# Fourier matmuls moved into the steps of the first attention, three score banks, a reordered opening and four modulation blocks moved ahead

## The diff under test

The Fourier mix no longer stands between block 7 and the attention. Half of the channel tables is computed inside block 7, the other in step 0; `y` of the four groups goes into steps 1, 5, 9 and 13, and each group's output, in two halves, into the two steps that follow. All of it uses bank 1. The scores use banks 4, 5 and 0 in rotation by head instead of two pairs, so scores of step i wait for the first row maximum of step i-1, not for both of step i-2. The Fourier tables, `ff` and the mask now lie in the raw weight buffers 2 and 3, and weight blocks 9, 10 and 11 are loaded after the last row maximum. Modulation parts 6 to 9 lose their own buffers: they are loaded in the loop of the input blocks and their dots stand ahead of VectorE's head normalisation. In the opening, `x` is loaded ahead of the vectors, `w_in` block 0 behind the first modulation block, the sum of squares of `x` is taken on TensorE square by square, the square-root table is loaded early, and small matmuls (`keep_clock`) stand in the gaps.

```diff
-MOD_EARLY, MOD_MID = 6, 10
+MOD_EARLY = 10
-        S_BANKS = [(4, 5), (0, 1)]
+        S_BANKS = (4, 5, 0)
+        def s_bank(i, e):
+            return bank[S_BANKS[(2 * i + e) % 3]]
+        Y_STEP = {1: 0, 5: 1, 9: 2, 13: 3}
...
 # SyncE, opening
             sp.dma_start(con[:, 0:C_END], t["consts"]).then_inc(const_in, 16)
-            sp.dma_start(vec[:, 0:V_END], t["vecs"]).then_inc(const_in, 16)
-            sp.dma_start(bmod[:], t["b_mod"]).then_inc(const_in, 16)
             for i in range(2):
                 sp.dma_start(h[:, 4 * i:4 * i + 4, :], t["xT"][:, 4 * i:4 * i + 4, :]).then_inc(x_in[i], 16)
-            load(0, t["w_in"][0])
+            sp.dma_start(vec[:, 0:V_END], t["vecs"]).then_inc(vec_in, 16)
+            sp.dma_start(bmod[:], t["b_mod"]).then_inc(vec_in, 16)
             for i in range(8):
                 sp.dma_start(modf[:, i], t["w_modf"][i]).then_inc(modf_in[i], 16)
+                if i == 0:
+                    load(0, t["w_in"][0])
...
 # SyncE, behind the input blocks (in their loop: if 2 * b < MOD_EARLY: load_mod(2 * b), load_mod(2 * b + 1))
+            sp.wait_ge(split_hi, lows(6))
+            sp.wait_ge(split_lo, lows(6))
+            sp.dma_start(dftc[:], t["dftc"]).then_inc(dft_in, 16)
+            sp.dma_start(dfts[:], t["dfts"]).then_inc(dft_in, 16)
+            sp.wait_ge(split_hi, lows(7))
+            sp.wait_ge(split_lo, lows(7))
+            sp.dma_start(mask[:], t["mask"]).then_inc(tab_in, 16)
+            sp.wait_ge(smax, 2 * len(PAIRS))
+            load_mod(10)
+            load_mod(11)
+            sp.wait_ge(four_full, FG)
             load(9, t["w_out"][1])
-            for m in range(MOD_EARLY, MOD_MID):
-                load_mod(m)
...
 # TensorE, opening
             silu_rows()
-            keep_clock(22)
+            keep_clock(16)
             pe.wait_ge(csilp_ready, 1)
             sum_x()
             first_rows(0)
+            keep_clock(3)
+            first_columns(0)
             norm_spread("x")
-            first_columns(0)
+            keep_clock(6)
...
+            def channel_tables(i):
+                pe.wait_ge(cw_ready, i) if i else pe.wait_ge(w4_in, 32)
+                if i == 0:
+                    pe.wait_ge(bank_free[bank_of(6, 1)], used(6) + 1)
+                for g in (2 * i, 2 * i + 1):
+                    for a in range(2):
+                        last = pe.matmul(bank[1][...], cs[...], w4[:, g, :], start=True, stop=True)
+                last.then_inc(cw_full, 1)
...
-            fourier_y(0)
-            for g in range(FG):
-                if g < FG - 1:
-                    fourier_y(g + 1)
-                fourier_out(g)
+            def fourier_step(i):
+                if i == 0:
+                    channel_tables(1)
+                if i in Y_STEP:
+                    fourier_y(Y_STEP[i])
+                for part in range(2):
+                    if i - 1 - part in Y_STEP:
+                        fourier_out(Y_STEP[i - 1 - part], part)
             def scores(i):
                 hp, w = PAIRS[i]
                 if i == 0:
-                    pe.wait_ge(four_lo, 4)
...
                 elif i == 1:
-                    for half in range(2):
-                        pe.wait_ge(bank_free[bank_of(6, half)], used(6) + 1)
+                    pe.wait_ge(bank_free[bank_of(6, 0)], used(6) + 1)
+                    pe.wait_ge(smax, 1)
                 else:
-                    pe.wait_ge(smax, 2 * (i - 1))
+                    pe.wait_ge(smax, 2 * i - 1)
...
                 if 2 <= i < len(PAIRS) + 2:
                     turn(i - 2)
+                fourier_step(i)
...
 # VectorE
             for m in range(MOD_EARLY):
                 mod_dot(m)
             for b in range(3, 8):
                 for half in (-1, 0, 1):
                     if (b, half) in HN_AFTER:
                         hn_scale(HN_AFTER[b, half])
...
             for i in range(len(PAIRS) + 1):
                 if i < len(PAIRS):
                     row_max(i)
+                if i == 0:
+                    channel_copy(1)
                 if i >= 1:
                     normalise(i - 1)
+                if i - 3 in Y_STEP:
+                    four_low(Y_STEP[i - 3])
```

More of the change, by code:

```diff
@@ L55 @@
 EARLY = {"mlp0": 0, "mlp1": 1, "mix2": 2, "ffn": 3}
-COLUMNS = ("x", "ctx", "pool")
+COLUMNS = ("ctx", "pool")
 THIRD = {"mlp0": FIRST["mlp0"] + 2, "mlp1": FIRST["mlp1"] + 2, "mix2": FIRST["aq"] + 2, "ffn": FIRST["ffn"] + 2}
@@ L86, in build_program @@
         sqx = at("sqx", [P, KC, S], F32, 32 * KB)
[L87 to L88 removed]
+        RAW0 = o
         raw = at("raw", [P, RAW, KC, BC], F32, o); o += 32 * KB
@@ L121, in build_program @@
         tm = at("tm", [P, 2, 2, S], F32, A + 60 * KB)
-        cs = at("cs", [P, 2 * P], F32, A + 60 * KB)
-        w4 = at("w4", [P, FG, P], F32, A + 61 * KB)
+        cs = at("cs", [P, 2 * P], F32, A + 78 * KB)
+        w4 = at("w4", [P, FG, P], F32, A + 76 * KB)
         uch = at("uch", [P, KC, L], F32R, A + 72 * KB)
         ucl = at("ucl", [P, KC, L], F32R, A + 64 * KB)
-        dftc = at("dftc", [P, 2, S], F32, A + 64 * KB)
-        dfts = at("dfts", [P, 2, S], F32, A + 68 * KB)
-        ff = at("ff", [P, FG, 2, S // 2], F32, A + 72 * KB)
+        dftc = at("dftc", [P, 2, S], F32, RAW0 + 16 * KB)
+        dfts = at("dfts", [P, 2, S], F32, RAW0 + 20 * KB)
+        ff = at("ff", [P, 2, 2, S // 2], F32, RAW0 + 24 * KB)
         sc = at("sc", [P, 3, 2, S], F32, A + 68 * KB)
@@ L132, in build_program @@
         tt = at("tt", [P, 2, S], F32, A + 84 * KB)
-        ysb = at("ysb", [P, 2, 4, P], F32, A + 80 * KB)
-        cw = at("cw", [P, FG, 2 * P], F32, A + 84 * KB)
+        ysb = at("ysb", [P, 2, 4, P], F32, RAW0 + 12 * KB)
+        cw = at("cw", [P, FG, 2 * P], F32, RAW0 + 8 * KB)
         sqs0 = at("sqs0", [P, S], F32, A + 88 * KB)
         sqs1 = at("sqs1", [P, S], F32, A + 72 * KB)
-        mask = at("mask", [P, 3, 256], F32, A + 24 * KB)
+        mask = at("mask", [P, 3, 256], F32, RAW0 + 28 * KB)
         csilb = at("csilb", [P, D], F32, A + 88 * KB)
         rrow = at("rrow", [P, 2, P], F32, A + 74 * KB)
+        xrow = at("xrow", [P, 2, P], F32, A + 73 * KB)
         ah = at("ah", [P, KC, S], F32R, A)
@@ L203, in build_program @@
         bank_free = [sem(f"bank_free{i}") for i in range(4)]
-        c_in, const_in, x_in, ctx_in = sem("c_in"), sem("const_in"), [sem(f"x_in{i}") for i in range(2)], sem("ctx_in")
+        c_in, const_in, vec_in, x_in, ctx_in = sem("c_in"), sem("const_in"), sem("vec_in"), [sem(f"x_in{i}") for i in range(2)], sem("ctx_in")
         modf_in = [sem(f"modf_in{i}") for i in range(8)]
@@ L337, in norm_sqs, with norm_row @@
             return sqs0 if name == "ctx" else sqs1
+        def norm_row(name):
+            return xrow if name == "x" else rrow
         def norm_banks(name):
@@ L461, in _ @@
                     sp.wait_ge(ctx_full, 4)
-                    sp.dma_start(dftc[:], t["dftc"]).then_inc(dft_in, 16)
-                    sp.dma_start(dfts[:], t["dfts"]).then_inc(dft_in, 16)
-                    mod_summed(sp, MOD_EARLY - 1)
                     sp.dma_start(cs[:], t["cs"]).then_inc(w4_in, 16)
                     sp.dma_start(w4[:], t["w4"]).then_inc(w4_in, 16)
+                    mod_summed(sp, MOD_EARLY - 1)
                     for c in range(QC):
                         sp.dma_start(tab[c::QC], t["rpb"][:, :, QC - 1 - c:QC - 1 - c + 48]).then_inc(tab_in, 16)
-            load(9, t["w_out"][1])
-            for m in range(MOD_EARLY, MOD_MID):
-                load_mod(m)
[L472 to L478, removed]
+            sp.wait_ge(split_hi, lows(6))
[9 more added lines that the diff above has]
+            sp.wait_ge(four_full, FG)
+            load(9, t["w_out"][1])
+            load(10, t["w_out"][2])
+            load(11, t["w_out"][3])
+            load_mod(12)
+            load_mod(13)
             m0 = FIRST["mlp0"]
@@ L587, in root @@
                 act.wait_ge(sum_full, i + 1)
-                out, c = (rrow[:, 0, :], P) if name not in COLUMNS else (rc[:, 0, 0:n // P], n // P)
+                out, c = (norm_row(name)[:, 0, :], P) if name not in COLUMNS else (rc[:, 0, 0:n // P], n // P)
                 act.activation(out, norm_banks(name)[0][:, 0:c], ACT.Sqrt, bias=eps_col, scale=P / D).then_inc(root_ready, 1)
@@ L604, in _ @@
             act.activation(csil[:], craw[:], ACT.Silu).then_inc(csil_ready, 1)
-            act.wait_ge(const_in, 48)
+            act.wait_ge(const_in, 16)
+            act.activation(rc[:, 0, 0:1], eps_col, ACT.Sqrt)
             for k in range(KC):
@@ L621, in _ @@
             rows_out(0)
+            split(0)
             for k in range(KC):
@@ L682, in y_copy, with four_high @@
                     act.wait_ge(four_full, g - 1)
-                act.activation(ysb[:, g % 2], bank[6 + g % 2][:].rearrange("p (a n) -> p a n", a=4), ACT.Copy).then_inc(y_ready, 1)
-            y_copy(0)
-            for g in range(FG):
-                if g < FG - 1:
```

(151 more changed lines are left out.)

14 lines of the change are left out of this document (4 added, 10 removed).

## The computation

```
mod = silu(c) @ w_mod[0] + b_mod[0]                 # likewise for c_ctx; six parts, and six more of layer 1
u  = rms_norm(x) * (1 + sc1) + sh1                  # uc likewise from ctx
f, q, k, v = split(u @ w_in)                        # 4 x 512 columns
kc, vc     = split(uc @ w_in[:, 1024:])
q, k, kc   = rms_norm of each head of 64
mixed  = real(fft2(f in 4 groups of 128, ortho))    # over 512 tokens and 128 channels
o_four = einsum('bgnc,gcd->bngd', mixed, w_four)
p      = softmax([q k_win / 8 + bias | q kc / 8])   # 8 heads, 8 x 16 windows
o_na   = p_win v_win + p_ctx vc
h = x + g1 * (concat(o_four, o_na) @ w_out)         # then the MLP, and all of layer 1 and block two
```

## The kernel as it stood

| | us |
|---|---|
| median of three executions (lowest, highest) | 1969.67 (1962.75, 1970.55) |
| profiled execution, its time | 1971.28 |
| its span | 1969.5 |
| TensorE busy | 1932.1 (98%) |
| VectorE busy | 967.1 (49%) |
| mean granted TensorE clock | 0.993 |
| TensorE, its longest wait for another engine between 60 and 330 us | 2.2 |
| one attention step, from the scores at 207.83 to those at 210.94 | 3.11 |
| one dot instruction of a modulation part (two to a part), mean of 72 | 1.68 |

### Profiler output for the unedited kernel

One profiled execution on the slowest core, in us unless ns is written; L12 is line 12 of the kernel. 1 busy time (PEld: TensorE's weight loads), 2 busy tenths in 40 slices (PEclk: granted clock), 3 DMA queues, 4 the chain that ended last, 5 costly groups with the idle time before them and its releaser, 6 DMA issues. The chain is left out here.

```text
span 1969.5 us, 25202 instructions
## 1 busy us (share of the span) xinstructions
PE 1932.1 (98%) x9932; PEld 1587.5 (81%) x9932; DVE 967.1 (49%) x1515; ACT 685.3 (35%) x907; POOL 944.7 (48%) x699
## 2 busy tenths in 40 slices
PE   7998999999999999999999999999999999999998
PEld 6875787888888888888888667888888888888886
DVE  4666849783755762232333562467654462222132
ACT  4232733121223432221233554456554342122222
POOL 3334365665656454545474213434444464545454
PEclk9999999999999999999999999999999999999999
DMA  8553133744542322222313012221212222232211
GB/s 328 189 171 136 44 150 130 276 171 149 192 153 82 147 86 99 93 107 85 107 64 135 24 42 102 86 85 66 86 65 86 107 86 107 86 107 86 107 64 43
DMA packets 42786, 223.11 MB, mean 113 GB/s; under 512 B 12737, under 2 KB 13249, under 8 KB 17345
## 3 DMA queue, kind: packets, MB, share of 16 engines
q1 hardware_dynamic: 42688, 221.77, 30.8%
HBM read 217.55 MB, written 2.10 MB: 112 GB/s over the span
## 5 line engine op out<-in xcount | busy, mean ns | idle before, releaser
L1011 POOL TENSOR_TENSOR wl<-raw,wh 128x512 fp32r<-128x512 f32 x611 | 862.3, 1442 | 955.1 <-ACT wh L557 842.1
L1116 PE MATMUL bank<-uh,wh 128*128 128x512 f32 x1416 | 564.6, 399 | 2.6 <-POOL wl L1011 2.2
L1118 PE MATMUL bank<-uh,wl 128*128 128x512 f32 x1416 | 552.7, 390 | 0.0
L1117 PE MATMUL bank<-ul,wh 128*128 128x512 f32 x1416 | 552.5, 390 | 0.0
L557 ACT ACTIVATE wh<-raw 128x2048 fp32r<-128x2048 f32 (+1 forms) x148 | 279.4, 1888 | 571.4 <-PE bank L1118 562.3
L1116 PE MATMUL bank<-ah,wh 128*128 128x512 f32 x848 | 331.2, 391 | 1.1 <-DVE al L1973 1.1
L1117 PE MATMUL bank<-al,wh 128*128 128x512 f32 x848 | 330.4, 390 | 0.0
L1118 PE MATMUL bank<-ah,wl 128*128 128x512 f32 x848 | 330.2, 389 | 0.0
L1116 PEld LDWEIGHTS bank<-uh,wh 128*128 128x128 f32 x1416 | 266.1, 188 | 69.0 <-issue 10.2
L1117 PEld LDWEIGHTS bank<-ul,wh 128*128 128x128 f32 x1416 | 266.3, 188 | 56.5 <-issue 3.6
L1118 PEld LDWEIGHTS bank<-uh,wl 128*128 128x128 f32 x1416 | 266.2, 188 | 56.2
(11 more groups left out here) (285 smaller groups left out, 2117.5 us busy)
## 6 DMA issues: line engine op xcount, KB each, us to landing
raw<-in_w SPq DMA_DIRECT2D x64, 1024.0 KB, 4.8
mraw<-in_w_modr SPq DMA_DIRECT2D x36, 1024.0 KB, 4.8
raw<-in_w_gu SPq DMA_DIRECT2D x22, 1024.0 KB, 4.8
raw<-in_w_hg SPq DMA_DIRECT2D x16, 1024.0 KB, 4.8
raw<-in_w_in SPq DMA_DIRECT2D x8, 1024.0 KB, 9.5
modf<-in_w_modf SPq DMA_DIRECT2D x8, 1024.0 KB, 20.5
raw<-in_w_out SPq DMA_DIRECT2D x8, 1024.0 KB, 5.0
raw<-in_w_dn SPq DMA_DIRECT2D x8, 1024.0 KB, 4.8
```

The lines of the kernel that those rows point to most:

```text
L1011: pool.tensor_tensor(wl[:, slot, c + k:c + k + 2], raw[:, b % RAW, k:k + 2], f32(wh[:, slot, c + k:c + k + 2]), ALU.subtract).then_inc(spl ...
L1116: pe.matmul(out, ah_, bh, start=first, stop=False)
L1117: pe.matmul(out, ah_, bl, start=False, stop=False)
L1118: return pe.matmul(out, al_, bh, start=False, stop=last)
```

## Measured

New time over old: 1.0031, so close to no change.

The change made the kernel slower by 0.3%: 1974.44 us, median of 12 (1971.49 to 1976.66), against 1969.59 for the kernel before, median of 12 taken beside it. The ratio is 1.0031, 95% interval 1.0022 to 1.0040. The profiled execution took 1976.24 us with a span of 1974.4; its mean granted clock is 0.991.

The account below looks back on a forecast made before the run. The prediction took TensorE to bound the kernel. Fourier stage -7, opening -3 and the wait for the moved dots +6 summed to -4 us; as the last could be smaller, it said 1965.0 us, range 1956.0 to 1973.0.

Parts of the forecast that it names:

- the Fourier stage: Between block 7 and the attention, 28.0 us: 5.4 to 7 us is waiting and lowered clock; moving its work counts -7 us.
- the opening: Start of the kernel: sum, root and first column come about 4 us earlier; counted as -3 us.
- a wait for the four moved dots: Block 4: TensorE waits once for the bank freed by VectorE's first head normalisation, delayed by dots of parts 6 to 9; +6 us.
- the last is done at about 116 us: VectorE, ahead of the first head normalisation: last dot of parts 6 to 9, by landings of 4.8 us, dots about 2.5.
- some 6 us: TensorE before block 4: one wait for the normalisation's bank, not repeated, since later normalisations take 4.1 us in a cadence above 6.
- a plain attention step is full: Attention steps: their 3.11 us hold no wait a filler could use, so the moved Fourier work itself stays.
- about 1 had been said: Attention steps: the first give back perhaps 1 us, and the last lose half of that to extra copies.
- The third score bank: Attention scores: should not bind, since the row maximum waited for is over well before the scores.
- The outcome that was said for the other side: Slower case, 1978 us: ScalarE's roots held up, half blocks wait anew, 15 us not 6, opening gives nothing; over 0.5% slower: 0.07.

## Looking back

### Why the prediction was wrong

The prediction was 1965 us, 4 us faster, with a range of 1956 to 1973; the kernel took 1974.44, 5 us slower. It named the three places that moved and the direction of each: the Fourier stage (-7), the opening (-3) and a wait for the four moved dots (+6). The last term was mis-sized by far: it measured +17.2.

**The main cause.** Modulation parts 6 to 9 were put, as loads, behind 32 small window copies that occupy SyncE for 20.8 us, and, as dots, ahead of VectorE's first head normalisation. That normalisation began at 121.8 us, and TensorE waited 14.6 us for the bank that it frees. With the four loads (and those of weight blocks 5 and 6 among them) issued ahead of the copies, and all else of the change kept, the kernel took 1957.07 us, and its span was 17.3 us shorter than with the change as it was made. With only the four parts' loads and dots moved, in the kernel before, a wait of the same kind, 14.7 us, arose, and the kernel took 1980.39 us, 12.5 more than the kernel before.

**The step that failed: "the last is done at about 116 us", hence "some 6 us" of waiting.** The prediction followed the parts from SyncE's issue to their landing, to the dots, to the normalisation behind them and to the bank that TensorE needs. This chain was the right one, and the wait came once, as said. Its links were sized too short: the last dot was done at 121.8 us. TensorE's ten head sums (the sums of squares for the head normalisation) mark where the time went: the stretch from the first of them, behind the first k block, to the fourth, inside block 4, took 17.2 us more than before, 11 more than forecast:

- Landing. The prediction took 4.8 us from issue to landing, the median of these loads over the whole kernel; the same page of the profile has 9.5 us for the eight input blocks, all of them loaded in the first 110 us. Here weight blocks 5, 6 and 7 were loaded at the same time, and the transfers ran at 402 GB/s from 100 to 110 us: part 6 was issued at 96.7 and VectorE could start on it at 103.7 (7.0 us); part 8 was issued at 106.1 and arrived at 112.7 (6.6). Both lie on the chain: 4 us.
- The dots. About 2.5 us a part was taken, though the mean dot instruction before was 1.68 us, 3.4 a part. The dots of 6 and 7 took 2.5 (1.22 for each instruction), but those of 8 and 9 ran beside GpSimd's split of a weight block, and took 9.0 us together (2.26 to 2.27 for three of the four instructions, 1.21 for the other, 1.09 for the small sum): 4 us more.
- The end of block 3 moved too. Both the window copies (75.2 us instead of 77.9) and the end of block 3 (110.4 instead of 112.9) came about 2.6 us earlier, so the opening neither shortened nor lengthened this wait.
- The clock, not reckoned at all. TensorE stopped at 111.4 us; the granted clock was 0.99 from 112 to 114 us and 0.50 (the lower level, 1.2 GHz) from 114 to 131, the last 5 us of it at work. With TensorE kept busy through the wait by 60 small matmuls, the product half behind it took 5.6 us instead of 7.9: 2.4 us.

4 + 4 + 2.4 on top of the 6 to 7 us reckoned (116.1 + 4.1 - 113.2 is 7.0) gives 16.4 to 17.4, against 17.2. The page *TensorE: Matmul & The Clock Gate* of the Trainium skill, in its section "What's actually happening", says that the clock goes to half when the array has been idle, and recovers with sustained work; by that rule a wait costs more than its length, and the traces agree, with 2.4 us here. On the slow dots, *SBUF — State Buffer* of the Trainium skill ("SBUF: two separate sides") says that a VectorE instruction with two inputs in SBUF and a GpSimd instruction that reads SBUF can't run at once: the one that starts second waits for the other to end. The trace agrees: the same dot instruction takes 1.22 us alone and 2.27 beside the split, one dot of the four (at 118.25) passed at 1.21 while an instruction of the split took 2.31, and the four instructions of the split take 7.9 us instead of 5.0.

**The Fourier placement: said -7, measured -9.7** from the fourth head sum, inside block 4, to block 8, the first product with `w_out`. The reading was right that a plain attention step is full, so that the moved work itself is not hidden: the stretch from the first scores to block 8 grew from 54.2 us to 72.2, while the stage of 28.0 us ahead of it went. What is saved is waiting (9.0 us before, 1.6 after) and the lowered clock (2.3). The waits inside the attention steps gave 2.4 of it, where about 1 had been said. The prediction also missed where part of the rest came from: about 4 us went because the four parts' loads and dots left the stage. With them alone moved, the Fourier stage fell from 28.0 us to 23.9.

**The third score bank: said not to bind, and it did not.** The plain step is 3.11 us before (207.83 to 210.94) and after (193.06 to 196.17), and no wait for a row maximum is among TensorE's waits after, where there was one of 0.6 us before.

**The opening: said -3, measured about -2.** Over the profiles of all runs, TensorE reached the first of the ten head sums at 100.27, 97.97 and 99.45 us with the old opening and at 97.70, 97.53, 97.90 and 96.71 with the new one: 1.8 us earlier in the mean, with a spread about as large. Part of the spread is the clock: before, it was 0.56 to 0.59 from 78 to 82 us, after, 0.54 to 0.60 from 76 to 80, and in other profiles of either opening it was 1.00 there. With the old opening put back into the kernel that issues the loads early, block 8 began 1.9 us later and the time was 1958.60 instead of 1957.07 us; the intervals of the times overlap. Its exact size stays open.

**The outcome that was said for the other side** (1978 us, each half block waiting anew because ScalarE's square roots come late as well) did not happen: the later normalisations caught up during block 4, and there was one wait, only a longer one.

The kernel after with its dots behind the second, third and fourth normalisation and its loads left late took 1961.60 us, with one wait of 3.5 us. So either end of the chain could have been mended. With the loads early the kernel took 1957.07 us and block 8 began at 234.42 instead of 239.87; by the traces the loads are the better end, though the intervals of the two times touch.

### What to carry to other kernels

When work is moved on an engine that is mostly idle, follow its input back to the instruction that issues the load: where SyncE issues in program order and spends 20 us on small copies, every load behind them is late, and the computing engine's idle time before it can't be used. Size such a chain by landings and durations taken from the busy stretch where it will run, not by medians over the kernel, and add the low clock that follows a pause. Then ask what stands behind the moved work in its engine's order, and whose bank that frees.

### What the runs showed of the hardware

- In the kernel with its dots behind the normalisations, a pause of 3.5 us on TensorE (123.1 to 126.6 us) was followed by a granted clock of 0.50 for the next 5.3 us of full work (126.6 to 131.9 us). The product half behind the pause took 8.1 us (126.60 to 134.71) against the 5.6 of the kernel whose TensorE was kept busy: the clock cost 2.5 us on top of the wait of 3.5.
- The small sum behind a dot, 128 by 2 elements, takes 0.16 us alone and 1.09 to 1.13 beside GpSimd's split: most of its time there is waiting.
- The waiting goes both ways: GpSimd's split of a weight block takes 5.0 us alone and 7.9 beside the dots.
- The 32 window copies, 64 KB each, held SyncE for 20.8 us, 0.65 us each, although each landed in 2.0 us (median).
